# Sparse attention with paired heads: scores on row halves, results on column halves, four weight buffers; post norms on two columns

## The edit

The scores of both heads of a pair are issued together, after the transposes of the pair's turn, with the heads alternating between partitions 0 to 63 and 64 to 127 and each head having score banks of its own. The results of both heads are issued together, alternating between output partitions 0 to 63 and 64 to 127 of `m[4]`; transposed weights have four buffers. The compressed branch runs on `m[4]` beside the first head. Weight copies for the output product, the squares of the recurrent branch and the last sums of squares have other places. In the six post norms the sum of squares comes out as two columns (token on the partition), and after root and reciprocal it is spread by a product with the identity and a matmul. In the S5 stage two small operations wait through `chain`.

```diff
 # ScalarE
-            root(post)
+            root_of_tokens(post)          # a(rstd[:, 0:2], m[5][:, 0:2], ACT.Sqrt, ...)
 ...
-            for q in range(3):
-                hi(c0 + 1, q)
+            hi(c0 + 1, 0)
+            lru_square(0, 3)
+            hi(c0 + 1, 1)
+            lru_square(3, 6)
+            hi(c0 + 1, 2)
+            lru_square(6, 8)
 ...
-            s.wait_ge(sem("cmp_vec"), 3)
-            a(p_cmp[:, :, :], p_cmp[:, :, :], ACT.Exp).then_inc(sem("cmp_exp"), 1)
             norm("lru", z, 8, lru_n, LT * P, None)
-            a(no_use[:, :], eps_col[:, :], ACT.Exp)
-            for q in range(3):
-                hi(c0 + 2, q)
+            a(exp_use[:, :], eps_col[:, :], ACT.Exp)
 ...
-            for it in range(NH + 3):
+            for it in range(NH + 1):
                 if it < NH:
                     att_exp(it)
+                if it == 0:
+                    s.wait_ge(sem("cmp_vec"), 3)
+                    a(p_cmp[:, :, :], p_cmp[:, :, :], ACT.Exp).then_inc(sem("cmp_exp"), 1)
+                if it == NH:
+                    lru_high(0, 3)
+                if it >= 4 and it % 2 == 0:
+                    att_result(it // 2 - 2)
+                if it:
+                    att_copy(it - 1)
+                if it in (2, 4, 6, 8):
+                    hi(PH["out1"][0], it // 2 - 1)
+                if it >= 4 and it % 2 == 0:
+                    att_square(it // 2 - 2)
+            lru_high(3, 6)
+            root_table()
+            lru_high(6, 8)
+            att_result(7)
+            att_square(7)
 # VectorE
-            e.reciprocal(rstd[:, :], rms[:, :]).then_inc(rstd_ready, 1)
-            v.wait_ge(rstd_ready, n + 1)
+            chain(e.reciprocal(rstd[:, 2:4], rstd[:, 0:2]))
+            e.tensor_tensor(rms[:, :].rearrange("p (b q) -> p b q", b=2), ident[:, :].unsqueeze(1).to_broadcast([P, 2, P]),
+                            rstd[:, 2:4].unsqueeze(2).to_broadcast([P, 2, P]), ALU.mult).then_inc(rstd_ready, 1)
+            v.wait_ge(sem("rstd_spread"), POSTS.index(post) + 1)
             def scale(k):
-                e.scalar_tensor_tensor(y[:, k, :], y[:, k, :], gain(k), rstd[:, :], ALU.mult, ALU.mult).then_inc(y_scaled, 1)
+                e.scalar_tensor_tensor(y[:, k, :], y[:, k, :], gain(k), bank[0][:, 0:T], ALU.mult, ALU.mult).then_inc(y_scaled, 1)
 ...
-                        v.wait_ge(sem("s_mm"), 2 * it + at_ + 1)
-                        e.scalar_tensor_tensor(s_att[:, b, at_, :], m[at_][:, 0:384], ...)
+                        v.wait_ge(sem("s_mm"), 4 * (it // 2) + 2 * at_ + b + 1)
+                        e.scalar_tensor_tensor(s_att[:, b, at_, :], score_bank[b][at_][:, 0:384], ...)
 ...
                 if it == 0:
-                    lo(c0 + 2, 0)
-                    lo(c0 + 2, 1)
-                if it == 2:
-                    lo(c0 + 2, 2)
+                    compressed()          # the softmax of the compressed branch, before ahead of the loop
+                if it == 3:
+                    lo(c0 + 2, 0)
 ...
-            lo(PH["out1"][0], 3)
+            for q in range(1, 4):
+                lo(PH["out1"][0], q)
 # TensorE, norm(name) of a post norm
-                mm(m[5][:, 0:T], ones[:, :], ssum[:, :], start=True, stop=False)
+                for tb in range(2):
+                    mm(m[5][:, tb:tb + 1], ssum[:, 128 * tb:128 * tb + 128], ones[:, 0:1], start=(tb == 0), stop=False)
 ...          # sq[:, DT - 1, :] in the same way
+        def spread(name):
+            pe.wait_ge(rstd_ready, NORM[name] + 1)
+            mm(bank[0][:, 0:T], ones[:, :], rms[:, :], start=True, stop=True).then_inc(sem("rstd_spread"), 1)
 # TensorE, attention
+            def pair_scores(j):
+                for at_ in range(2):
+                    kt = (28, 32)[at_] + j // 4
+                    if j:
+                        pe.wait_ge(sem("s_bias"), 4 * j - 1 + at_)
+                    for h in range(2):
+                        pr = slice(64 * h, 64 * h + 64)
+                        mm(score_bank[h][at_][:, 128:384], z[pr, 16 + j, 128:256], z[pr, kt, :], start=True, stop=True)
+                    for h in range(2):
+                        pr = slice(64 * h, 64 * h + 64)
+                        mm(score_bank[h][at_][:, 0:128], z[pr, 16 + j, 0:128], z[pr, kt, 0:128], start=True, stop=True).then_inc(sem("s_mm"), 1)
+            turn_hidden(0)
+            lru_sum(0, 2)
+            turn_hidden(1)
+            pair_scores(0)
 ...          # second layer of the compression, lru_sum(2, 8), scores of the compressed branch
+            def pair_results(j):
+                pe.wait_ge(sem("pct_cp"), j + 1)
+                if j:
+                    pe.wait_ge(sem("o_cp"), j)
+                o = [m[4][64 * h:64 * h + 64, :] for h in range(2)]
+                head = lambda h: slice(64 * (2 * (j // 4) + h), 64 * (2 * (j // 4) + h) + 64)
+                for h in range(2):
+                    mm(o[h][:, 0:T], v_cmp[:, head(h)], pt_cmp[:, j % 2, h, :], start=True, stop=False)
+                for at_ in range(2):
+                    pe.wait_ge(sem("pt_cp"), 2 * (2 * j + 1) + at_ + 1)
+                    for h in range(2):
+                        mm(o[h][:, 0:T], v_tok[:, 0, at_, head(h)], pt_att[:, (2 * j + h) % 4, at_, 0:T], start=False, stop=False)
+                    for h in range(2):
+                        last = mm(o[h][:, 128:T], v_tok[:, 1, at_, head(h)], pt_att[:, (2 * j + h) % 4, at_, T:384], ...)
 ...
-            lru_sum(0, 3)
-            pe.wait_ge(sem("cmp_vec"), 1)
-            scores(0)
-            lru_sum(3, 8)
             for it in range(NH + 2):
-                if it + 1 < NH:
-                    scores(it + 1)
                 if 1 <= it <= NH:
                     if it % 2:
                         cmp_weights(it // 2)
                     transposes(it - 1)
-                if it >= 2:
-                    results(it - 2)
-                if it == NH:
-                    nsa_sum(0, 6)
-            nsa_sum(6, 8)
-            gemm("out1", x_act, 16, act_tile("out1"), entered="out1")
+                if it % 2 == 0 and it + 2 < NH:
+                    pair_scores(it // 2 + 1)
+                if it >= 3 and it % 2:
+                    pair_results(it // 2 - 1)
+            gemm("out1", x_act, 16, act_tile("out1"), entered="out1", between=nsa_sums)   # sums 0-6 after tile 0, 7 after tile 1
             norm("post1")
+            spread("post1")
```

More of the change, by code:

```diff
@@ L105, in build @@
     no_use = at("no_use", 110.65625, [P, 1])
+    exp_use = at("exp_use", 110.71875, [P, 1])
     counted = at("counted", 110.6875, [P, 2])
@@ L134, in build @@
     s_att = at("s_att", A + 40, [P, 2, 2, 384])
-    pt_att = at("pt_att", A + 51, [P, 2, 2, 384])
+    pt_att = at("pt_att", A + 51, [P, 4, 2, 384])
     lru_n = at("lru_n", A + 78, [P, LT, T])
@@ L207, in build @@
     five_c = [bank[0], bank[1], m[4], m[5], bank[0], bank[1]]
+    score_bank = [m[0:2], bank]
     SKEW = 16
@@ L463, in root, with root_of_tokens @@
             a(rms[:, :], m[5][:, 0:T], ACT.Sqrt, bias=eps_col[:, :], scale=1.0 / D).then_inc(root_taken, 1)
+        def root_of_tokens(post):
+            s.wait_ge(sum_spread, NORM[post] + 1)
+            a(rstd[:, 0:2], m[5][:, 0:2], ACT.Sqrt, bias=eps_col[:, :], scale=1.0 / D).then_inc(root_taken, 1)
         def root_table():
@@ L572, in hidden, with lru_square @@
                 a(hid_t[:, kv, :], m[kv][0:NG * NCMP, 0:T], ACT.Gelu_apprx_tanh).then_inc(sem("hid_ready"), 1)
-            for q in range(3):
-                hi(c0 + 1, q)
+            def lru_square(k0, k1):
+                for k in range(k0, k1):
+                    s.wait_ge(sem("blk_ready"), 3)
+                    a(lru_n[:, k, :], z[:, k, :], ACT.Square).then_inc(squared, 1)
+            hi(c0 + 1, 0)
[4 more added lines that the diff above has]
+            lru_square(6, 8)
             hidden(0)
@@ L585, in _ @@
                 pr = slice(64 * h, 64 * h + 64)
-                a(k_cmp[pr, :, h, :], m[0][pr, 0:60].rearrange("p (a h n) -> p a h n", a=2, h=2)[:, :, h, :],
+                a(k_cmp[pr, :, h, :], m[4][pr, 0:60].rearrange("p (a h n) -> p a h n", a=2, h=2)[:, :, h, :],
                   ACT.Copy).then_inc(sem("cmp_cp"), 1)
-            a(v_cmp[:, :], m[1][0:NCMP, 0:256], ACT.Copy).then_inc(sem("cmp_cp"), 1)
-            for k in range(8):
-                a(lru_n[:, k, :], z[:, k, :], ACT.Square).then_inc(squared, 1)
-            s.wait_ge(sem("cmp_vec"), 3)
-            a(p_cmp[:, :, :], p_cmp[:, :, :], ACT.Exp).then_inc(sem("cmp_exp"), 1)
+            a(v_cmp[:, :], m[4][0:NCMP, 64:320], ACT.Copy).then_inc(sem("cmp_cp"), 1)
             norm("lru", z, 8, lru_n, LT * P, None)
-            a(no_use[:, :], eps_col[:, :], ACT.Exp)
-            for q in range(3):
-                hi(c0 + 2, q)
+            a(exp_use[:, :], eps_col[:, :], ACT.Exp)
             def att_exp(hh):
@@ L615, in att_copy, with att_square @@
```

(137 more changed lines are left out.)

## What the kernel has to compute

```python
def nsa_mixer(q, k_c, v_c, k_s, v_s, k_w, v_w, gates, ...):   # 16 heads of 64, 4 KV heads, 256 tokens
    kc, vc = compress(k_c, ...), compress(v_c, ...)           # 15 compressed keys
    s_c = einsum('bsgrd,bngd->bgrsn', q, kc) * scale + bias_c
    o_c = einsum('bgrsn,bngd->bsgrd', softmax(s_c) * any_c, vc)
    # selected blocks (16 of 4: every block) and window (512 of 256 tokens: every token), each:
    s = einsum('bqgrd,bkgd->bgrqk', q, k) * scale + bias;  o = einsum(softmax(s), v)
    return gt[..., 0:1] * o_c + gt[..., 1:2] * o_s + gt[..., 2:3] * o_w

def first_block(...):
    y = concatenate([rms_norm(y_lru, gnorm_lru), rms_norm(y_nsa, gnorm_nsa)], axis=-1)
    h = h + rms_norm(y @ w_out, norm_mix_post)
    f = square(relu(rms_norm(h, norm_mlp_pre) @ mlp_w1)) @ mlp_w2
    h = h + rms_norm(f, norm_mlp_post)
    h = h + sigmoid(h @ ple_gate) * (p @ ple_proj)
# second_block: two layers h = h + rms_norm(mixer(rms_norm(h))); h = h + rms_norm(ffn(rms_norm(h))),
# the mixers being stick-breaking attention with GLA, and an S5 state-space model
```

## Baseline

| | before |
|---|---|
| time, median of 3 runs | 3654.17 us (3653.29 to 3658.29) |
| the profiled execution's own time / its span | 3653.85 us / 3652.0 us |
| PE busy | 3487.9 us (96%) |
| DVE busy | 2332.6 us (64%) |
| ACT busy | 1844.4 us (51%) |
| granted TensorE clock, mean | 0.968 |

### One profiled run, no edit

How to read it: one execution, slowest core, us unless ns; L and a number is a source line. 1 busy time by engine, 2 the same in 40 slices (tenths; PEclk the granted TensorE clock), 3 DMA queues, 4 the chain that set the end, 5 groups by cost and what they waited for, 6 DMA issues and landing times.

```text
span 3652.0 us, 63248 instructions
## 1 busy us (share of the span) xinstructions
PE 3487.9 (96%) x21734; PEld 3040.3 (83%) x21734; DVE 2332.6 (64%) x3749; ACT 1844.4 (51%) x2784; POOL 506.5 (14%) x546
## 2 busy tenths in 40 slices
PE   9999999999999999999999999999569999999997
PEld 8886878888888888878788888888458788888886
DVE  5776565555555766775765565778975665565566
ACT  5466454545454554544544444554554554444443
POOL 0000410011114100124000001124012100000105
PEclk9998999999999999999999999998589999999999
DMA  6560446565556555544455555653036466565555
GB/s 212 173 188 32 161 146 191 184 194 185 191 184 190 172 187 168 164 135 150 149 185 194 184 189 190 196 188 107 25 99 189 139 191 193 184 190 190 184 187 187
DMA packets 176004, 615.99 MB, mean 169 GB/s; under 512 B 18998, under 2 KB 28280, under 8 KB 175624
## 3 DMA queue, kind: packets, MB, share of 16 engines
q1 hardware_dynamic: 173180, 609.35, 52.1%
q10 hardware_dynamic: 2700, 4.96, 0.5%
HBM read 611.35 MB, written 2.88 MB: 168 GB/s over the span
## 4 chain that ended last, share of the span: by engine, by line
PE 89%; DVE 8%; ACT 1%; issue 1%; DMA 1%; POOL 0%; ACTq 0%; DVEq 0%; SPq 0%; POOLq 0%
PE bank L1849 53%; PE bank L1852 27%; PE m L1872 2%; DVE prod L1632 1%; DVE w_lo L984 1%; DVE st L1635 1%; DVE st L1637 1%; PE m L1874 1%; PE m L1862 1%; PE m L2055 0%; DVE y L1009 0%; PE m L2338 0%; PE m L2076 0%; PE m L2240 0%; ACT w_hi L426 0%
## 5 line engine op out<-in xcount | busy, mean ns | idle before, releaser
L984 DVE TENSOR_TENSOR w_lo<-w_raw,w_hi 128x1024 fp32r<-128x1024 f32 x1086 | 1335.4, 1251 | 826.7 <-ACT w_hi L426 821.4
L1849 PE MATMUL bank<-act,w_hi 128*128 128x512 f32 x6016 | 1513.1, 393 | 8.6 <-DVE w_lo L984 7.8
L426 ACT ACTIVATE w_hi<-w_raw 128x1024 fp32r<-128x1024 f32 x1090 | 1130.2, 1055 | 397.0 <-PE bank L1852 349.0
L1849 PEld LDWEIGHTS bank<-act,w_hi 128*128 128x128 f32 x6016 | 1082.5, 189 | 209.1 <-DVE w_lo L984 9.0
L1852 PEld LDWEIGHTS bank<-act,w_lo 128*128 128x128 f32 x6016 | 821.0, 190 | 58.9
L1852 PE MATMUL bank<-act,w_lo 128*128 128x256 f32 x6016 | 838.9, 282 | 0.0
L1849 PE MATMUL bank<-ffn,w_hi 128*128 128x512 f32 x2432 | 613.6, 393 | 1.3 <-DVE w_lo L988 1.0
L435 ACT ACTIVATE low<-bank 128x256 f32<-128x256 f32 x542 | 207.8, 383 | 778.9 <-PE bank L1852 778.1
L1849 PEld LDWEIGHTS bank<-ffn,w_hi 128*128 128x128 f32 x2432 | 436.2, 189 | 79.7 <-DVE w_lo L988 1.4
L992 DVE TENSOR_TENSOR ev<-bank,low 128x256 f32<-128x256 f32 x468 | 198.4, 424 | 248.4 <-ACT low L435 242.9
L1852 PEld LDWEIGHTS bank<-ffn,w_lo 128*128 128x128 f32 x2432 | 333.9, 190 | 25.2
(11 more groups left out here) (403 smaller groups left out, 2529.0 us busy)
## 6 DMA issues: line engine op xcount, KB each, us to landing
w_raw<-stream SPq DMA_DIRECT2D x1148, 512.0 KB, 3.4
bias<-toeplitz SPq DMA_DIRECT2D x4, 512.0 KB, 9.6
out<-res SPq DMA_DIRECT2D x4, 512.0 KB, 2.9
res<-x_t SPq DMA_DIRECT2D x2, 512.0 KB, 7.5
res<-x_t ACTq DMA_DIRECT2D x2, 512.0 KB, 10.6
bias<-toeplitz SPq DMA_DIRECT2D x4, 256.0 KB, 11.0
b_raw<-s_b ACTq DMA_DIRECT2D x1, 1024.0 KB, 5.9
c_raw<-s_c ACTq DMA_DIRECT2D x1, 1024.0 KB, 5.9
```

Of the source, the lines that this page charges most:

```text
L426: a(w_hi[:, q, :], w_raw[:, q, :], ACT.Copy).then_inc(hi_ready, 1)
L984: e.tensor_tensor(w_lo[:, q, :], w_raw[:, q, :], w_hi[:, q, :].bitcast(F32), ALU.subtract).then_inc(lo_ready, 1)
L1849: mm(bank[w][:, 0:2 * n], w_hi[:, q, wt], x(h * hk + k, 0, 2 * n), start=(h == 0 and k == 0), stop=False)
```

## Timing with the edit

The kernel needs nearly the same time, 0.37% less.

| | before | after |
|---|---|---|
| time, median of 6 runs | 3653.62 us (3652.45 to 3658.29) | 3639.77 us (3638.22 to 3644.85) |
| the profiled execution's own time / its span | 3653.85 us / 3652.0 us | 3638.22 us / 3636.4 us |
| PE busy | 3487.9 us | 3459.7 us |
| DVE busy | 2332.6 us | 2325.8 us |
| ACT busy | 1844.4 us | 1840.3 us |

The ratio is 0.9963, with a 95% interval of 0.9951 to 0.9975: 13.9 us by the medians. The two profiled executions lie 15.6 us apart in span; the one of after was the fastest of its six.

A forecast was written before the change was run, and what follows sets the result against it. TensorE paced the attention loop; with halves side by side the bound was to move to VectorE and ScalarE. Loop 8, moved square sums 3.5 and post norms 5.5 us sum to 17 us, so 3637 us, range 3627 to 3648.

The forecast's parts named there:

- Main cause: Attention loop: scores on row halves and results on column halves run side by side; a pair costs TensorE 5.5 us.
- Where the gain lies: First attention heads: the clock drops again until about 311 us, but four heads pass in that time where two did.
- Start of the loop: Attention loop: head 0's transposes come at about 287 instead of 291.17 us, since the long wait before them stays.
- Pace of the loop: Attention loop: 4.2 to 4.4 us a head, not 4.5, with VectorE and ScalarE as the bound.
- End of the loop: Attention loop: remaining eleven heads at 4.35 us put the last transposes near 357 instead of 364.98 us, 8 us gained.
- Moved sums of squares: End of attention: moving the last square sums behind the first output tiles gives about 3.5 us.
- Post norms: Six post norms: each loses a 1.76 us reciprocal, gains three small operations; about 1 us net each, say 5.5 us.
- The way to slower: Attention loop: clock stays at 0.50, sixteen heads take 5.5 us each, tail doubles, ending near 3661 us; slower 0.04.

## Looking back

### Why the prediction was right in its size and where steps of it missed

The forecast was 3637 us, 17 us less, in a range of 3627 to 3648; measured were 3639.77 us, 13.9 us less.

- **Main cause.** The prediction said that scores of two heads on the two row halves and results on the two column halves would run side by side. They do: the results of a pair took 2.03 us where one head's took 2.02, and the scores of two heads 2.93 us where one head's took 2.93 at the same clock. With only this alternation taken out and all else left, the kernel took 3652.1 us. That is 12.1 us more than a kernel with the same attention stage on the same chip, and only 3.9 us (0.12%) less than before. This is what made the kernel faster. The Trainium skill says the same of this engine ("TensorE: Matmul & The Clock Gate", Part 3: Packing small matmuls): tiles in different rows or columns of the array run concurrently. The trace agrees, with the 2.03 us. The prediction's own evidence was stronger than it knew: it counted 768 instructions in 54 us of the S5 stage, but in the same stretch the same line issued 256 more into another tile, 1024 in all.
- **Where the gain lies.** Most of it came while the clock was low. Head 0's transposes started 4.5 us earlier and head 4's 11.5 us earlier; the nine heads from head 4 to 13 added 1.8 us. The prediction had this in kind (about four heads up to 311 us where two passed before). By 311 us the transposes of six heads had begun where before it was three.
- **Start of the loop.** Forecast at 287 us, measured 286.63 us: the compressed softmax on VectorE (277.47 to 282.48 us) stands in front of the first transposes, as said.
- **Pace of the loop.** It forecast 4.2 to 4.4 us a head, not 4.5, with VectorE and ScalarE as the new bound. Measured were 4.17 us, but for another reason, so the figure was partly luck. In the window from 310 to 320 us VectorE was busy for 8.28 and ScalarE for 8.87 of 10 us, and neither was full. The limit was a ring over two score buffers: TensorE's transposes of 0.89 us stand between VectorE's gates and the bias two heads on. With a third buffer the kernel took 3629.1 us, 10.9 us less than with two, and only then were VectorE (9.6 to 9.9) and ScalarE (9.1 to 9.9) full. So TensorE's need fell by 3.5 us a pair at the full clock, and 0.7 us of it (9.05 to 8.35) reached the time.
- **End of the loop.** The last transposes came at 354.21 us, 3 us earlier than the forecast 357: 10.8 us gained and not 8. By its own terms the forecast should have said 358.9 us, as 311 and eleven heads at 4.35 make that, and 6 us gained. At head 13 the lead was 13.3 us. It shrank because TensorE had nothing to do from 346.0 to 348.9 us, the clock stood at 0.50 from about 347.7 to 354.5 us, and the seventh pair's results took 3.8 us where the eighth's took 2.03.
- **Moved sums of squares.** This term was too large: forecast 3.5 us, measured 1.2 us: from the last transposes to the first tile behind the output product's first pair went 20.48 to 19.26 us. The sums were moved and not removed: 3.02 and 0.45 us of them now stand between the first output tiles. That TensorE starts the output product sooner came back in part as waiting inside the first pair of tiles, which takes 12.8 us without the sums where it took 11.2. From 366.6 us its steps come 0.88 us apart and not 0.70. That is about the pace at which GpSimd makes their operands (0.92 us each, by the median). It can only begin with them at 365.59 us, as they come out of the norm that the postponed sums belong to:

```profile
365.59 6.65 POOL L1746 TENSOR_TENSOR act<-z,act 128x256 fp32r<-128x256 f32 x8 [5.32 <-ACT act L665]
```

- **Post norms.** This term failed too, and by the most: "about 1 us net, six times, say 5.5 us". Measured were 0.64, 0.44, 0.65, 0.61, 0.12 and 0.66 us, 3.1 us in all. The reciprocal of 1.76 us went. In its place came one of 0.18 us, the product with the identity of 0.42 and a spreading matmul of 0.70, which leaves 0.46 us. The root fell from 0.48 to 0.27 us, and the sum hardly at all (0.62 us for four matmuls of one column, 0.71 for two of 256). In the fifth norm, where the clock was falling (0.82 in the window from 2862 to 2864 us), the spreading matmul took 1.24 us. And 1.14 us of VectorE's subtraction for the next weights, which fitted into the wait for sum and root, is now as long as that wait. Moving the subtraction behind the product gained nothing (stretches of 6.29 us, not 6.09). With the post norms as before and the attention stage as changed, the kernel took 3643.8 us.
- **The way to slower.** The prediction feared a clock of 0.50 all through. It stood at 0.68, 0.83, 1.00, 0.83 and 1.00 in the five windows from 290 to 340 us, though TensorE was busy for only 8.22, 7.30, 6.78, 7.74 and 7.55 us of them. So part of the fear came true: the clock fell in the loop, but never for long.

Attention 12.0 and norms 3.1 us stand against forecasts of 11.5 and 5.5. That the first pair agrees so well is luck in part: the start and the loop gave 2.8 us more than forecast and the moved sums 2.3 us less. What is left of the 15.6 us in span, 0.5 us, and the 1.7 us between that and the medians, lie within the spread of the runs; their cause stays open.

### What to carry to other kernels

Matmuls that fill half of the array's rows or columns should be issued in turn with partners on the other half. With the two heads one after the other the rest of this change gave 3.9 us instead of 13.9, and 3.1 of them are the norms'. Once the busiest engine's work is cut, write down the ring of waits over each double buffer, with every engine in it: 4.18 us of steps bounded this loop while no engine was more than 89% busy, and 3 KB more of buffer per partition were worth 10.9 us, against 13.9 for the whole change. The same buffer in the kernel before gave 6.5 us: even there the ring held up the first heads. A cheaper small operation that needs a hop over another engine is worth its saving less each hop and less whatever work used to hide in the old wait. And work moved out of one engine's way is late for the engines that need its result: 3.5 us of sums of squares, moved behind the first output tiles, brought 1.2 us.

### What the runs showed of the hardware that was not expected

- In the changed kernel the granted clock fell to 0.50 (1.2 GHz) five times between 276 and 370 us: at about 279, 289, 303, 320 and 348 us. The first, second and last fall came while TensorE was idle, for 5.57, 3.29 and 2.86 us; the third came some 2 us after it had been idle for 1.81 us. In the window from 310 us, ahead of the fourth, it was busy for 6.78 of 10 us and never idle for more than 1.27 us at a time. Each time the clock was back at 1.00 (2.4 GHz) after 3 to 7 us. Before, it stayed at 0.50 from about 285 to 311 us. The Trainium skill ("TensorE: Matmul & The Clock Gate", HAM oscillation) describes kernels in which waits between bursts make the clock fall again and again; the trace agrees, with the five falls.
- A matmul of one column is not cheap: four of them with their weight loads took 0.62 us, two of 256 columns 0.71 us.
- An engine with time to spare on average can still hold up a loop by a burst. With the results of a pair's two heads one after the other, TensorE had 2 us more work per pair, where by its own work it had been idle for 2.8 us (5.5 of 8.35 us), and the pair still grew by 0.6 us.
